# Norms between two matrix products, worked in two halves of the tokens

**Profile.** The page is one execution under the profiler, slowest core; times in us unless marked ns, Lnnn a source line. Parts: engine busy times, 40 slices in busy tenths (PEclk is TensorE's granted clock), DMA queues, the critical chain, the costliest instruction groups (busy, mean ns, idle before and its releaser), DMA issues.

```text
span 2670.1 us, 28692 instructions
## 1 busy us (share of the span) xinstructions
PE 2423.8 (91%) x11181; PEld 1855.1 (69%) x11181; DVE 1001.9 (38%) x1872; ACT 1008.6 (38%) x1651; POOL 1116.2 (42%) x616
## 2 busy tenths in 40 slices
PE   5999879899999989987989999987997888999997
PEld 2777647577777758764756777775786666888886
DVE  1678852131112169985213111215211582203322
ACT  2335564333223232556434331324222573322223
POOL 1347724433434534872443343452432322444443
PEclk7999989899999989998989999998998998999998
DMA  6544301244453333220123343332222111343331
GB/s 208 197 158 150 103 1 48 95 158 158 165 178 131 95 96 91 87 69 7 48 95 107 130 135 134 102 88 87 64 63 62 48 25 33 102 129 100 89 101 48
DMA packets 166678, 265.72 MB, mean 100 GB/s; under 512 B 28304, under 2 KB 52368, under 8 KB 166544
## 3 DMA queue, kind: packets, MB, share of 16 engines
q1 hardware_dynamic: 158192, 249.54, 29.5%
q10 hardware_dynamic: 8352, 14.35, 1.6%
HBM read 255.46 MB, written 8.39 MB: 99 GB/s over the span
## 4 chain that ended last, share of the span: by engine, by line
PE 77%; DVE 10%; ACT 6%; POOL 3%; issue 2%; DMA 1%; SPq 0%; DVEq 0%; ACTq 0%
PE bank L571 23%; PE bank L573 22%; PE bank L572 22%; DVE bank L1751 3%; DVE acc L1777 2%; PE bank L541 2%; DVE y L1656 1%; POOL w_lo L2122 1%; PE bank L860 1%; PE bank L699 1%; POOL conv_acc L2168 1%; PE bank L846 1%; DVE x_all L1650 1%; PE bank L553 1%; PE bank L836 1%
## 5 line engine op out<-in xcount | busy, mean ns | idle before, releaser
L2122 POOL TENSOR_TENSOR w_lo<-w_raw,w_hi 128x1024 fp32r<-128x1024 f32 x344 | 815.1, 2392 | 1057.5 <-ACT w_hi L1043 1057.0
L571 PE MATMUL bank<-h_hi,w_lo 128*128 128x512 f32 x1728 | 699.1, 405 | 67.0 <-POOL w_lo L2122 39.1
L572 PE MATMUL bank<-h_lo,w_hi 128*128 128x512 f32 x1728 | 681.1, 394 | 0.0
L573 PE MATMUL bank<-h_hi,w_hi 128*128 128x512 f32 x1728 | 681.0, 394 | 0.0
L1043 ACT ACTIVATE w_hi<-w_raw 128x1024 fp32r<-128x1024 f32 x344 | 341.6, 1040 | 840.0 <-PE bank L573 813.0
L571 PEld LDWEIGHTS bank<-h_hi,w_lo 128*128 128x128 f32 x1728 | 328.7, 190 | 191.4 <-issue 115.3
L573 PEld LDWEIGHTS bank<-h_hi,w_hi 128*128 128x128 f32 x1728 | 329.2, 191 | 71.4
L572 PEld LDWEIGHTS bank<-h_lo,w_hi 128*128 128x128 f32 x1728 | 329.9, 191 | 66.3 <-issue 3.1
L1751 DVE SCALAR_TENSOR_TENSOR bank<-a_pad,params,bank 128x512 f32<-128x512 f32 x406 | 275.8, 748 | 1.9
L571 PE MATMUL bank<-f_hi,w_lo 128*128 128x512 f32 x512 | 202.2, 395 | 7.7 <-DVE columns L1596 7.7
L573 PE MATMUL bank<-f_hi,w_hi 128*128 128x512 f32 x512 | 200.2, 391 | 0.0
(11 more groups left out here) (287 smaller groups left out, 3235.0 us busy)
## 6 DMA issues: line engine op xcount, KB each, us to landing
w_raw<-in_w_ff SPq DMA_DIRECT2D x128, 512.0 KB, 4.3
w_raw<-in_w_in SPq DMA_DIRECT2D x112, 512.0 KB, 3.7
w_raw<-in_w_ada SPq DMA_DIRECT2D x96, 512.0 KB, 4.7
w_raw<-in_w_in SPq DMA_DIRECT2D x64, 256.0 KB, 3.1
w_raw<-in_w_out SPq DMA_DIRECT2D x32, 512.0 KB, 3.8
w_raw<-in_w_mod SPq DMA_DIRECT2D x24, 512.0 KB, 5.6
x_spill<-x_all ACTq DMA_DIRECT2D x3, 2048.0 KB, 10.6
x_old<-x_spill ACTq DMA_DIRECT2D x2, 2048.0 KB, 9.2
```

The lines of the kernel that those rows point to most:

```text
L571: pe.e.matmul(ps, w_lo[t][:, c0:c0 + P], hi, start=first, stop=False, skip_group_check=True)
L572: pe.e.matmul(ps, w_hi[t][:, c0:c0 + P], lo, start=False, stop=False, skip_group_check=True)
L573: return pe.e.matmul(ps, w_hi[t][:, c0:c0 + P], hi, start=False, stop=last, skip_group_check=True)
L2122: pool.e.tensor_tensor(w_lo[t][:, place], raw[s][:, 0:size], w_hi[t][:, place].bitcast(F32), ALU.subtract).then_inc(raw_free[s], 1)
```

**Old kernel.**

| | us |
|---|---|
| median of 3 runs (lowest to highest) | 2664.9 (2661.5 to 2667.0) |
| the profiled execution | 2671.7 |
| its span, first to last instruction | 2670.1 |
| TensorE busy in it | 2423.8 (91%) |
| VectorE, ScalarE, GpSimd busy | 1001.9, 1008.6, 1116.2 |
| mean granted TensorE clock | 0.943 of full |

**Reference program.**

```python
h = rms_norm(x, g_pre_mix[l]) * (1 + sc_mix) + sh_mix
y = mixer(h, ...)                                  # ends with @ w_out[l]
x = x + gt_mix * rms_norm(y, g_post_mix[l])
h = rms_norm(x, g_pre_mlp[l]) * (1 + sc_mlp) + sh_mlp
f = jnp.square(jax.nn.relu(h @ w_ff1[l])) @ w_ff2[l]
x = x + gt_mlp * rms_norm(f, g_post_mlp[l])
```

**Change tried.** At the four places the last group of the old product and the first group of the next are made in halves of 256 tokens (`HALF`), and all work of the norms between them too, in a routine `seam` on each engine.

TensorE makes the last two blocks of the old group first for tokens 0 to 255, then for 256 to 511, with the sum of y's squares and the sums of x's squares of the first half between the products of the second half (`finish_half`, `square_half`). The first group of the next product follows in the same way: first half of the tokens, with the second half's sums between, then the second half. w_out's two earlier blocks take both halves in turn. The results of two tiles of one half share a bank (`half_of`). All eight squares of x are summed by TensorE alone, in products by ones; GpSimd adds none of them. y's last square goes to TensorE directly. ScalarE, VectorE and GpSimd do per half what they did at full width; on ScalarE the splitting of the next product's two blocks (`have`) is placed inside this work, and one table load stands at the start of a seam.

The plan of weights has its first two modulation blocks of each MLP moved behind the first two blocks of up0. At the last place `rot` is made, and the DMAs of context and rope are issued, after the seam, which ends with the splitting of the following block (`ahead`). The scaling columns of the next norm are computed ahead of the seam. The first norm and the last are unchanged.

The diff, cut to the core (the loops that call these, and the marks of the semaphores, which get a half as their last part, are left out; the indentation is shortened by eight):

```diff
 follow = deque(follow)
+follow.extendleft([None] * 2)
 for step in MLP_ORDER:
...
+    def have(self, blk):
+        while blk not in self.ready:
+            self.step()
+    def drop(self, blk):
+        self.have(blk)
+        self.ready.remove(blk)
+    def ahead(self):
+        while self.next < len(plan) and not self.ready:
+            self.step()
...
+def square_place(n):
+    return (ssum, sq_ring[1], sq_ring[0])[n % 3]
+def half_of(bank, s):
+    if s is None:
+        return banks.of[bank][:, :], full.at(*bank)
+    n = bank[-1]
+    pair = (*bank[:-1], n - n % 2, s)
+    return banks.of[pair][:, HALF[n % 2]], full.at(*pair)
...
+    def finish_half(c, s):
+        bank = ("sum_square", c)
+        ps = banks.of[bank] if s else banks.take(bank, (rstd_ln, (c, "post", 1)))
+        pe.wait_ge(*sq_added.at(c, "post", DT - 2, s))
+        pe.e.matmul(ps[:, HALF[s]], ones[:, :], ssum[:, HALF[s]], start=True, stop=False)
+        pe.wait_ge(*squared.at(c, "post", DT - 1, s))
+        pe.e.matmul(ps[:, HALF[s]], ones[:, :], sq_ring[1][:, HALF[s]], start=False, stop=True).then_inc(
+            full.mark(*bank, s), 1)
+        if s:
+            banks.release(bank)
+    def square_half(c, n, s):
+        bank = ("mean_square", c)
+        ps = banks.take(bank, (rstd_ln, (c, 1))) if (n, s) == (1, 0) else banks.of[bank]
+        for i in (n - 1, n):
+            pe.wait_ge(*squared.at(c, i, s))
+            m = pe.e.matmul(ps[:, HALF[s]], ones[:, :], square_place(i)[:, HALF[s]], start=i == 0, stop=i == DT - 1)
+            m.then_inc(full.mark(*bank, s) if i == DT - 1 else sq_read.mark(c, i, s), 1)
+        if (n, s) == (DT - 1, 1):
+            banks.release(bank)
+    def seam(c, last, c2, first, beside=None):
+        key, kt, rhs, bank, drained = last
+        n_kh = kt // 4
+        def half(ps, blk, m, k, operand, s, start, stop):
+            hi, lo, ready = operand
+            pe.wait_ge(*ready)
+            return three(ps, slot_of[blk], 512 * k + P * m, hi[:, HALF[s]], lo[:, HALF[s]], start, stop)
+        def take_pairs(s):
+            return [banks.take((*bank(n), s), drained(n + 1, s)) for n in (4, 6)]
+        pair = [take_pairs(0), take_pairs(1) if n_kh > 2 else None]
+        for kh in range(n_kh - 2):
+            blk = (key, 1, kh)
+            feed.drop(blk)
+            block_ready(blk)
+            for m in range(4):
+                for s in range(2):
+                    for k in range(4):
+                        mm = half(pair[s][m // 2][:, HALF[m % 2]], blk, m, k, rhs(4 * kh + k), s,
+                                  kh == 0 and k == 0 and m % 2 == 0, False)
+            read_by[blk] = block_read, blk
+            mm.then_inc(block_read.mark(*blk), 1)
+        beside_b = {(0, 1): (finish_half, (c, 0)), (1, 0): (square_half, (c2, 1, 0)),
+                    (1, 1): (square_half, (c2, 3, 0)), (1, 2): (square_half, (c2, 5, 0)),
+                    (1, 3): (square_half, (c2, 7, 0))}
+        for s in range(2):
+            if pair[s] is None:
+                pair[s] = take_pairs(s)
+            for j in range(2):
+                kh = n_kh - 2 + j
+                blk = (key, 1, kh)
+                if s == 0:
+                    feed.drop(blk)
+                    block_ready(blk)
+                for m in range(4):
+                    if s and (j, m) in beside_b:
+                        do, which = beside_b[j, m]
+                        do(*which)
+                    for k in range(4):
+                        mm = half(pair[s][m // 2][:, HALF[m % 2]], blk, m, k, rhs(4 * kh + k), s,
+                                  kh == 0 and k == 0 and m % 2 == 0, j == 1 and k == 3)
+                    if j and m % 2:
+                        mm.then_inc(banks.close((*bank(4 + m - 1), s)), 1)
+                if s and j == 0:
+                    read_by[blk] = block_read, blk
+                    mm.then_inc(block_read.mark(*blk), 1)
+                elif s:
+                    read_by[blk] = full, (*bank(6), 1)
+        key, rhs, bank, drained = first
+        ps = [banks.take(bank(m), drained(m)) for m in range(4)]
+        beside_a = {(0, 2): (finish_half, (c, 1)), (1, 1): (square_half, (c2, 1, 1)),
+                    (1, 2): (square_half, (c2, 3, 1)), (1, 3): (square_half, (c2, 5, 1))}
+        for j in range(2):
+            blk = (key, 0, j)
+            feed.drop(blk)
+            block_ready(blk)
+            for k in range(4):
+                if (j, k) in beside_a:
+                    do, which = beside_a[j, k]
+                    do(*which)
+                for m in range(4):
+                    half(ps[m][:, HALF[0]], blk, m, k, rhs(4 * j + k, 0), 0, j == 0 and k == 0,
+                         j == 1 and k == 3)
+        square_half(c2, 7, 1)
+        blk = (key, 0, 0)
+        for k in range(4):
+            for m in range(4):
+                mm = half(ps[m][:, HALF[1]], blk, m, k, rhs(k, 1), 1, k == 0, False)
+        read_by[blk] = block_read, blk
+        mm.then_inc(block_read.mark(*blk), 1)
+        blk = (key, 0, 1)
+        for m in range(4):
+            if m and beside:
+                beside(m - 1)
+            for k in range(4):
+                mm = half(ps[m][:, HALF[1]], blk, m, k, rhs(4 + k, 1), 1, False, k == 3)
+            mm.then_inc(banks.close(bank(m)), 1)
+        read_by[blk] = full, bank(3)
+        feed.ahead()
+        if beside:
+            beside(3)
...
+    def seam(c, last, n_kh, evac, c2, first, sh):
+        act.e.preload_act_table_set(LN_EXP)
+        for kh in range(n_kh):
+            feed.drop((last, 1, kh))
+        for n in range(4, DT):
+            evac(n, 0)
+        finish_rstd((c, "post", 0), ("sum_square", c), rstd[:, HALF[0]], 0)
         for n in range(DT):
-            act.wait_ge(*h_tmp.at(c, n))
-            act.e.activation(h_hi[n][:, :], mod_tmp[n % 4][:, :], ACT.Identity, bias=sh[:, n:n + 1]).then_inc(
-                h_hi_ready.mark(c, n), 1)
+            square_x(c, c2, n, 0)
+            if n == 4:
+                feed.have((first, 0, 0))
+        evac(4, 1)
+        evac(5, 1)
+        finish_rstd((c2, 0), ("mean_square", c2), rstd[:, HALF[0]], 0)
+        for n in range(3):
+            h_part(c2, n, sh, 0)
+        feed.have((first, 0, 1))
+        evac(6, 1)
+        evac(7, 1)
+        for n in range(3, 6):
+            h_part(c2, n, sh, 0)
+        finish_rstd((c, "post", 1), ("sum_square", c), rstd[:, HALF[1]], 1)
+        for n in range(6, DT):
+            h_part(c2, n, sh, 0)
+        for n in range(DT):
+            square_x(c, c2, n, 1)
+        finish_rstd((c2, 1), ("mean_square", c2), rstd[:, HALF[1]], 1)
+        for n in range(DT):
+            h_part(c2, n, sh, 1)
+        for kh in range(2):
+            feed.drop((first, 0, kh))
+        feed.ahead()
...
+    def seam(c, last, n_kh, evac, ready, g, old, c2, first, s2, sh):
+        for kh in range(n_kh):
+            feed.drop((last, 1, kh))
+        for n in range(4, DT):
+            evac(n, 0)
+        residual(c, y, ready, g, old, 0)
+        evac(4, 1)
+        evac(5, 1)
+        def evac_rest():
+            evac(6, 1)
+            evac(7, 1)
+        modulate(c2, s2, sh, 0, evac_rest)
+        residual(c, y, ready, g, old, 1)
+        modulate(c2, s2, sh, 1)
+        for kh in range(2):
+            feed.drop((first, 0, kh))
+        feed.ahead()
+        gemv_add()
...
+    def seam(c, last, n_kh, c2, first):
+        for kh in range(n_kh):
+            feed.drop((last, 1, kh))
+        for n in range(4, 7):
+            add_square(c, n, 0)
+        feed.have((first, 0, 0))
+        for n in range(4, 7):
+            add_square(c, n, 1)
+        feed.have((first, 0, 1))
+        for kh in range(2):
+            feed.drop((first, 0, kh))
+        feed.ahead()
...
-        mean_square("second")
```

326 lines of the change are left out of this document (186 added, 140 removed).

**Estimate beforehand.** TensorE was taken as the bound, with time to gain only where it idles or runs at its lower clock. Seams -24, clock +10, rotation +6, late blocks +1 make about -7 from 2664.9: 2658 us, range 2636 to 2678.

**Outcome.** Run time stayed within half a per cent, down by 0.43%.

The changed kernel takes 2651.93 us (median of 5 runs, 2649.05 to 2655.02); the kernel before, on the same chip, 2664.9 (5 runs, 2660.66 to 2667.04). The ratio is 0.9957, with a 95% interval of 0.9944 to 0.9971. That is 11.5 us less by the ratio and 13.0 by the medians; the forecast was 2658 us, 7 less. The profiled execution took 2651.93 us, its span is 2649.9.

What follows compares the result with a forecast made beforehand.

Steps and rivals of the forecast that it cites:

- the clock: One spell at 1.2 GHz in most seams: 2 us behind w_out, 3 behind down3, 10 in all.
- the rotation: Behind the last seam, TensorE waits 5.6 us for the rotation matrix: 5 us lost, and 1 for the clock.
- late blocks: The first ordinary weight block after each seam comes 0.3 us late: 1 us in all.
- (1): In the seams, a 512-column product as two of 256 costs 0.012 us more: 3.5 us behind w_out, 2.3 behind down3.
- (2): TensorE's sums of squares, 16 for x and 4 for y at 0.43 us each, cost 8.6 us a seam.
- (3): TensorE waits in the seams, the norm chain outlasting the work over it: 11.6 us behind w_out, 14.1 behind down3.
- The sign named beforehand: At each seam, idle TensorE time of 10 to 15 us in five or six pieces would show the forecast right.
- The hold-up of VectorE by GpSimd's remainders: Seams: GpSimd's remainders let about one two-SBUF-input VectorE step through per instruction; without this, stalls are 7.7 and 10.4 us.
- rival A: In the seams, GpSimd and VectorE mostly miss each other and the clock holds: 2638 us, chance 0.27.
- rival B: Stalls keep TensorE at 1.2 GHz through the second half of every seam: 2676 us, chance 0.20.
- C: Half products wait for their weight loads, 0.07 us each, 134 us in all: 2790 us; chance 0.05 together with D.
- D: The rearranged queues fill no gap in the seams and the halves cost 12 us: 2677 us; chance 0.05 together with C.

Runs made afterwards that it cites:

- experiment 8: The kernel before, with every 512-column product of the common split-weight routine made as two of 256: 2750.5 us against 2663.7, ratio 1.0329.
- experiment 7: The changed kernel, with tiles 2 to 7 in the seams' sums of x's squares summed over 2 columns a half instead of 256: 2655.6 us, ratio 0.9969.
- experiment 2: The changed kernel, with ScalarE's table load behind the roundings of the seam's weight blocks, not ahead of them: 2650.7 us, ratio 0.9950.
- experiment 4: The kernel before, unchanged, profiled a second time: 2663.5 us, ratio 0.9995.
- experiment 3: The changed kernel, with GpSimd writing zeros instead of computing remainders for the first two weight blocks behind each seam: 2643.1 us, ratio 0.9915.
- experiment 5: The changed kernel, with the remainders of the second weight block behind each seam computed by VectorE instead of GpSimd: 2639.2 us, ratio 0.9908.
- experiment 9: The changed kernel, with GpSimd again adding the even tiles' squares of x in the seams, in halves: 2660.8 us, ratio 0.9989.

**Why the prediction was right, and where its steps were off.**

**The sum** came out at -8.2 us in the seams, where the forecast had -7; the 11.5 us of the ratio lie within its range. But the sum was nearer than its terms. Seam by seam, with the clock and the rotation put where it expected them and 1 us for late blocks apart, the forecast gained 4.6, 2.3 and 4.6 and lost 3.7; the ledger gained 4.6, 3.1 and 6.5 and lost 6.0. Errors of 2 us in the third and the fourth cancel, and that is luck.

**(1) Half products**: 0.0106 us a pair (experiment 8) for 0.012. Right, 1.4 us too dear over the 960 pairs.

**(2) Sums of squares**: a pair laid between products takes 0.86 us (0.98 from its start to the second product behind it, less the 0.12 of one product; experiment 7's rows), so 0.43 each. Right.

**(3) Stalls**: places and releasers were as forecast but for one, the sizes too long. Behind w_out, forecast then measured: late weights 0.3, 0.40; sum for y 0.6, 0.39; first h 1.4, 1.26; second sum for y 1.6, 1.17; h of tile 3 0.4, none; h of tile 4 1.6, 1.31; squares of the second half 2.8, 2.10; last chain 2.9, 2.59. That is 11.6 against 9.2; the next block's 0.41 was forecast apart, at 0.3. Behind down3 14.1 against 11.8, with 2.8 forecast and 2.93 measured at its start. Of that start, the table load is 1.1 us (experiment 2) and the thin cover of 48 half products the rest. The sign named beforehand, 10 to 15 us in five or six pieces, was met in size behind down3 only, and there in seven pieces; behind w_out it is 9.6 us in eight.

**What the sum left out**: a wait costs more than its bracket shows. The last product ahead of the 1.26 us starts at 508.79, the first behind it at 510.33 and the next at 510.52: 1.73 us for what takes 0.24 without a wait, so 1.49 for a wait of 1.26. Some 0.23 us for each of eight waits are 1.8 us a seam. That ate most of the 2.3 or 2.4 us by which the stalls were shorter than forecast. This is the step that was wrong, and its two halves nearly cancel. For a w_out seam the terms are then 27.3 + 3.0 - 3.1 - 8.6 - 9.6 - 1.8 - 1.7 (clock) = 5.5 us gained, where the ledger has 4.6 and 6.5; for the second seam 27.6 + 3.0 - 2.0 - 8.6 - 11.8 - 1.6 - 1.7 = 4.9, where it has 3.1. Of the 1.8 us that lack there, 0.4 is the wait ahead of the next block, and 0.3 comes from experiment 4, where the old gap had one spell less at the lower clock (116.7 for 117.8). About 1 us I can't place.

**The hold-up of VectorE by GpSimd's remainders**: right, in mechanism and size. I priced it by rival A at 3.9 and 3.7 us a seam; taking it away returned 14.5 us over four (experiment 3), and 13.4 with the work kept (experiment 5). Each GpSimd instruction let about one VectorE step through, as the earlier trace rows had it.

**The clock**: one spell in most seams, forecast at 10 us; 13.7 measured, in eight spells of 1.70, some of it beside waits: one in each of the first three seams (forecast 2 and 3 us), five in the fourth and around the rotation behind it. The place was right behind w_out (525 and 1385, behind the 2.10) and wrong behind down3: there the clock fell at 904 and 1757, with the first wait, and in the second seam it held behind all that followed. Experiment 7 had 23.9 and experiment 9 32.4, the latter all but level with the kernel before: rival B in small.

**The rotation matrix**: the wait was forecast at 5.6 and measured at 5.55. Its consequence for the clock was forecast at 1 us; undone, the place gives back 7.4 for the 6 of the forecast.

**Rivals.** A asks that VectorE is hardly held up; that is what experiment 5 makes true, at 2639 us where A had 2638. The nearness is partly luck: A had 5 us for the clock, where that run has 13.7, and stalls of 36.2 us, where it has 32.0. In the changed kernel itself A didn't hold. B didn't come, C and D are excluded by experiment 8 and by the trace.
